# A two-block transformer layer on one core: weight panels as one fp32 product instead of three fp32r products

**Profiler page.** The page is one execution under the profiler, slowest core; times in us unless marked ns, Lnnn a source line. Parts: engine busy times, 40 slices in busy tenths (PEclk is TensorE's granted clock), DMA queues, the critical chain, the costliest instruction groups (busy, mean ns, idle before and its releaser), DMA issues.

```text
span 3366.5 us, 37934 instructions
## 1 busy us (share of the span) xinstructions
PE 2421.2 (72%) x14596; PEld 2000.0 (59%) x14596; DVE 2813.5 (84%) x3429; ACT 1011.6 (30%) x1570; POOL 1311.9 (39%) x1054
## 2 busy tenths in 40 slices
PE   8778999999999999998989999067036620004444
PEld 8768999997888888887989889022012210001111
DVE  7798877889887888898678867994999989997777
ACT  1413444345645454455545553001000000000000
POOL 6452111113110110122000112675867778886663
PEclk7789999999999999999999999589568865556677
DMA  9526978887897997895553347999999999999997
GB/s 386 201 58 245 345 274 315 329 304 283 307 331 268 328 325 278 324 319 194 179 188 126 128 154 263 411 410 427 427 427 427 427 426 425 427 428 427 427 427 324
DMA packets 224364, 1070.78 MB, mean 318 GB/s; under 512 B 24568, under 2 KB 30712, under 8 KB 158264
## 3 DMA queue, kind: packets, MB, share of 16 engines
q0 software_dynamic: 120480, 706.53, 52.3%
q1 hardware_dynamic: 103704, 361.82, 30.2%
HBM read 1062.75 MB, written 3.67 MB: 317 GB/s over the span
## 4 chain that ended last, share of the span: by engine, by line
PE 48%; DMA 19%; DVE 15%; POOL 12%; issue 5%; ACT 2%; SPq 0%; DVEq 0%; POOLq 0%; ACTq 0%
PE ps L640 47%; DMA wide<-in_up,idx_t 10%; POOL wide L1906 4%; POOL wide_b L1906 3%; DMA raws<-in_up,idx_t 2%; POOL raws L1906 2%; DMA a_raws<-in_ada 2%; DMA raws<-in_down,idx_t 2%; DVE wide L2763 2%; DVE raws_r L1922 1%; DVE a_acc L1946 1%; DVE wide_b L2763 1%; DVE raws L2763 1%; POOL a_acc L1906 1%; DMA wide_b<-in_up,idx_t 1%
## 5 line engine op out<-in xcount | busy, mean ns | idle before, releaser
L640 PE MATMUL ps<-opa_both,w_hi 128*128 128x256 f32 (+1 forms) x5024 | 1154.4, 318 | 39.5 <-DVE raws_r L1922 14.4
L1922 DVE TENSOR_TENSOR raws_r<-raws,w_hi 128x1024 fp32r<-128x1024 f32 x607 | 733.6, 1234 | 194.3 <-ACT w_hi L1259 191.4
L640 PEld LDWEIGHTS ps<-opa_both,w_hi 128*128 128x128 f32 x5024 | 832.9, 194 | 104.6 <-issue 32.8
L640 PE MATMUL ps<-opa_both,raws_r 128*128 128x256 f32 x3152 | 884.6, 285 | 0.0
L1259 ACT ACTIVATE w_hi<-raws 128x1024 fp32r<-128x1024 f32 x607 | 637.4, 1057 | 617.4 <-PE ps L640 368.2
L640 PEld LDWEIGHTS ps<-opa_both,raws_r 128*128 128x128 f32 x3152 | 609.9, 193 | 7.7
L640 PE MATMUL ps<-wide,mix 128*128 128x512 f32 x328 | 196.0, 753 | 538.2 <-DMA wide<-in_up,idx_t 538.1
L640 PE MATMUL ps<-opb_both,w_hi 128*128 128x512 f32 (+1 forms) x1952 | 572.0, 360 | 8.4 <-DVE raws_r L1922 6.9
L1772 POOL DMA_DIRECT2D a_raws<-in_ada x320 | 170.3, 533 | 984.6 <-DVE a_acc L1946 817.6
L640 PEld LDWEIGHTS ps<-wide,mix 128*128 128x128 f32 x328 | 75.7, 243 | 657.3 <-issue 631.6
L640 PE MATMUL ps<-opb_both,raws_r 128*128 128x256 f32 x1616 | 442.8, 282 | 0.0
(11 more groups left out here) (456 smaller groups left out, 3073.1 us busy)
## 6 DMA issues: line engine op xcount, KB each, us to landing
raws<-in_w SPq DMA_DIRECT2D x607, 512.0 KB, 4.6
a_raws<-in_ada POOLq DMA_DIRECT2D x320, 512.0 KB, 5.8
a_raws<-in_ada SPq DMA_DIRECT2D x28, 512.0 KB, 7.7
raws<-in_ada SPq DMA_DIRECT2D x24, 512.0 KB, 8.3
acts<-in_ada SPq DMA_DIRECT2D x12, 512.0 KB, 7.5
x_res<-in_xT SPq DMA_DIRECT2D x1, 2048.0 KB, 12.5
out<-x_res SPq DMA_DIRECT2D x2, 1024.0 KB, 24.2
wide<-in_up,idx_t POOLq DMA_INDIRECT x112, 28.4
```

The lines of the kernel that those rows point to most:

```text
L640: return nc.tensor.matmul(out, lhs, rhs, start=start, stop=stop)
L1922: TT(w_lo[p % RAW].rearrange("p b n -> p (b n)"), raw[p % RAW], w_hi[p % HI][:, :, :].rearrange("p b n -> p (b n)").bitcast(F32), ALU.subt ...
```

**Old kernel.**

| | before |
|---|---|
| measured time | 3370.82 us (3370.72 to 3374.98) |
| span of the profiled execution | 3366.5 us |
| busy: PE, PEld | 2421.2 us (72%), 2000.0 us (59%) |
| busy: DVE, ACT, POOL | 2813.5 us (84%), 1011.6 us (30%), 1311.9 us (39%) |
| DVE subtraction of the panels (L1922) | 607 times 1234 ns, 733.6 us |
| ACT copy of the panels (L1259) | 607 times 1057 ns, 637.4 us |
| chain of waits that ended last | PE 48%, DMA 19%, DVE 15%, POOL 12%, issue 5%, ACT 2% |
| DMA | 1070.78 MB, mean 318 GB/s |
| DMA in slice 5 of 40 (336 to 421 us) | busy 9 tenths, 345 GB/s |
| DMA in slices 27 to 39 (from 2188 us) | busy 9 tenths, 410 to 428 GB/s; PE clock granted 4 to 8 tenths and 9 in one slice |

**Task.**

```python
def first_block(x, c, ...):      # modulation from c @ w_ada; then
    # u, q, k, v, gates = norm(x) @ w_in    (2048 x 8192)
    # state space branch on u, attention on q, k, v
    # x += gate * (merge of both branches) @ w_out
    # x += gate * relu(norm(x) @ w_ff1)**2 @ w_ff2     (2048 x 8192 x 2048)

def second_block(x, c, ...):     # modulation from c @ ada_w; then
        h = rms_norm_2(x, norm_mix_g[l]) * (1 + sc1[:, None]) + sh1[:, None]
        x = x + gt1[:, None] * hybrid_mixer(...)           # h @ w_in_2, attention and an LRU, @ w_out_2
        h = rms_norm_2(x, norm_ffn_g[l]) * (1 + sc2[:, None]) + sh2[:, None]
        x = x + gt2[:, None] * peer_ffn(h, peer_wq[l], peer_keys[l], peer_down[l], peer_up[l])

def peer_ffn(h, wq, keys, down, up):
    # 8 heads x 16 chosen of 16384 experts for each token: 128 rows of down and 128 of up a token
    act = gelu(jnp.einsum('td,thkd->thk', x_c, down[e_c])) * g_c
    return jnp.einsum('thk,thkd->td', act, up[e_c])
```

**Change tried.** Every panel is multiplied as it lands, in plain fp32: eight products of 256 columns, one for each block. The fp32r copies of the panels, of the operands and of the compressed blocks are gone, and with them the ScalarE and VectorE work that made them and the sums of the two halves of a bank. The space goes to four more landing buffers (ten in all) and to an own place for the merged operand. TensorE waits for the panel's landing itself. The gather's slots are the same 14 pieces in another order.

```diff
-RAW, HI, AHEAD = 6, 4, 3
+RAW, LANDED = 10, 6
...
             def panel(p, out, rhs, c0, first, last, ready=None):
 
-                hi, lo = w_hi[p % HI], w_lo[p % RAW]
-                pe.wait_ge(S["lo"], p + 1)
+                pe.wait_ge(land[p % RAW], landed(p))
                 for b in range(8):
                     if ready and c0 + b in ready[2]:
                         pe.wait_ge(S[ready[0]], ready[1] + ready[2][c0 + b] + 1)
-                    mm(out, hi[:, b, :], rhs[0][:, c0 + b, :], first and b == 0, False)
-                    mm(out, hi[:, b, :], rhs[1][:, c0 + b, :], False, False)
-                    m = mm(out, lo[:, b, :], rhs[0][:, c0 + b, :], False, last and b == 7)
+                    m = mm(out, w[p % RAW][:, b, :], rhs[c0 + b], first and b == 0, last and b == 7)
                 m.then_inc(S["panel"], 1)
...
-                    nc.scalar.activation(w_hi[p % HI][:, :, :].rearrange("p b n -> p (b n)"), raw[p % RAW],
-                                         ACT.Copy).then_inc(S["hi"], 1)
...
-                    act.wait_ge(S["panel"], done)
-                    if n >= 2:
-                        act.wait_ge(S["hid"], n - 1)
-                    nc.scalar.activation(mix[:, n % 2, :], ps[:, j % 4, T:2 * T], ACT.Copy).then_inc(S["fhalf"], 1)
...
+                    act.wait_ge(S["panel"], halves(PAN["ff"] + 64 * q, j, q == 0)[1] + 1)
+                    nc.scalar.activation(mix[:, n % 2, :], ps[:, j % 4, 0:T], ACT.Relu).then_inc(S["fsum"], 1)
+                    act.wait_ge(S["fsum"], n + 1)
+                    nc.scalar.activation(opb[j], mix[:, n % 2, :], ACT.Square).then_inc(S["hid"], 1)
...
-                    TT(w_lo[p % RAW].rearrange("p b n -> p (b n)"), raw[p % RAW],
-                       w_hi[p % HI][:, :, :].rearrange("p b n -> p (b n)").bitcast(F32),
-                       ALU.subtract).then_inc(S["lo"], 1)
...
-                    rest_to(done + AHEAD)
                     dve.wait_ge(S["panel"], done)
-                    link(STT(x_res[:, j, :], ps[:, j % 4, 0:T], modcol(gate, 1, j), x_res[:, j, :], ALU.mult, ALU.add))
-                    STT(x_res[:, j, :], ps[:, j % 4, T:2 * T], modcol(gate, 1, j), x_res[:, j, :], ALU.mult,
+                    STT(x_res[:, j, :], ps[:, j % 4, 0:T], modcol(gate, 1, j), x_res[:, j, :], ALU.mult,
                         ALU.add).then_inc(S["freed_d"], 1)
```

More of the change, by code:

```diff
@@ L244, with landed, emptied @@
 PLACES = [q % 12 if q < 48 else (0, 1, 2, 3, 10, 11)[q % 6] for q in range(64)]
-BEFORE = PLACES.count(HALVES)
+BEFORE = [PLACES.count(HALVES + r) if r < LANDED else 0 for r in range(RAW)]
+def landed(p):
+    return 16 * (BEFORE[p % RAW] + p // RAW + 1)
+def emptied(slots):
+    return max(p for p in range(STREAM) if p % RAW in slots) + 1
 USE = [PLACES[:q + 1].count(PLACES[q]) for q in range(64)]
@@ L319 @@
 DOTTED = 8
-RING = (3, 7, 8, 9, 10, 0, 1, 4, 5, 11, 2, 6, 12, 13)
-EMPTY = {3: STREAM - 3, 7: STREAM - 2, 8: STREAM - 2, 9: STREAM - 2, 10: STREAM - 2, 4: STREAM - 1, 5: STREAM - 1,
-         11: STREAM - 1, 2: STREAM, 6: STREAM, 12: STREAM, 13: STREAM}
+RING = (9, 10, 11, 0, 1, 6, 2, 3, 7, 8, 4, 5, 12, 13)
+EMPTY = {**{2 + i: emptied((2 * i, 2 * i + 1)) for i in range(5)}, 7: STREAM - 2, 8: STREAM - 2, 12: STREAM, 13: STREAM}
 SLOT = [(0, 1, SLOTS)[n % 3] if n < FIRST else RING[(n - FIRST) % SLOTS] for n in range(4 * PICKS)]
@@ L346 @@
 SEMS = """
-small xload rload bload land0 land1 land2 land3 land4 land5 aland0 aland1 aland2 aland3 aland4 aland5 bland0 bland1 bland2 bland3 hi lo panel freed_a freed_d init csl ada adan adaf part ypart rsq
-adaps adacol sq ss mean rs nt nh op chain_v chain_p chain_a par ang waves bf ab k0 k0c bt btc cs cx vmm wdone prod
-ymm yadd yg ghi glo gmul msig mterm hid fhalf fsum ffc line_ps line line_out bias vt vtc sc sm ex pn tp ptc pv ov
+small xload rload bload land0 land1 land2 land3 land4 land5 land6 land7 land8 land9 aland0 aland1 aland2 aland3 aland4 aland5 bland0 bland1 bland2 bland3 panel freed_a freed_d init csl ada adan adaf part ypart rsq
+adaps adacol sq ss mean rs nt op chain_v chain_p chain_a par ang waves bf ab k0 k0c bt btc cs cx vmm wdone prod
+ymm yadd yg gmul msig mterm hid fsum line_ps line line_out bias vt vtc sc sm ex pn tp ptc pv ov
 uop gn zsq zss zmean zrs zy zsw0 zsw1 zrot blkd lsig lsq lgel gsig rnn kcc ksq kss kmean krs kcd vcc vctp vctc
-vtt2 vtc2 gtt gtc csc cmx cex cpn cpt ptct ysq yss yrs yy yhi yop hft hfc scc eix g1 gg used
+vtt2 vtc2 gtt gtc csc cmx cex cpn cpt ptct ysq yss yrs yy hft hfc scc eix g1 gg used
 gat0 gat1 gat2 gat3 gat4 gat5 gat6 gat7
@@ L431, in build @@
         sb("spacer", [P, 136])
[L432 to L436, removed]
+        raws = sb("raws", [P, LANDED, PW])
         a_raws = sb("a_raws", [P, HALVES, PW])
@@ L439, in build @@
         a_acc = sb("a_acc", [P, HALVES, PW])
-        place = a_raw + raw
+        place = a_raw + [raws[:, i, :] for i in range(LANDED)]
         with ExitStack() as late:
             wide = late.enter_context(nc.sbuf_tensor("wide", [P, 6, D], F32))
-        w_hi = [sb(f"w_hi{i}", [P, 8, P], F32R) for i in range(HI)]
-        opa_both = sb("opa_both", [P, DC, 2, T], F32R)
-        opa_hi, opa_lo = opa_both[:, :, 0, :], opa_both[:, :, 1, :]
+        raws_b = sb("raws_b", [P, RAW - LANDED, PW])
+        raw = [raws[:, i, :] for i in range(LANDED)] + [raws_b[:, i, :] for i in range(RAW - LANDED)]
+        w = [r.rearrange("p (b n) -> p b n", b=8) for r in raw]
+        opa_t = sb("opa", [P, DC, T])
+        merged = sb("merged", [P, DC, T])
+        opa = [opa_t[:, c, :] for c in range(DC)]
         acts = sb("acts", [P, 32, T])
@@ L459, in build @@
             wide_b = over_b.enter_context(nc.sbuf_tensor("wide_b", [P, 4, D], F32))
-        opb_both = sb("opb_both", [P, DC, 2, T], F32R)
-        opb_hi, opb_lo = opb_both[:, :, 0, :], opb_both[:, :, 1, :]
+        sb("lower", [P, 2, D])
+        opb_t = sb("opb", [P, DC, T])
+        opb = [opb_t[:, c, :] for c in range(DC)]
         def flat(ap):
@@ L492, in build @@
         u_buf, r_buf = raw16[:, 0:8, :], raw16[:, 8:16, :]
+        yrow = [acts[:, k, :] if k < 8 else u_buf[:, k - 8, :] for k in range(DC)]
         i_buf, q_buf = acts[:, 20:28, :], acc16[:, 5:13, :]
@@ L498, in build @@
         blk = [flat(acts[:, i:i + 4, :])[:, 0:960] for i in (10, 16)]
-        opb_flat = opb_both[:, :, :, :].rearrange("p k x t -> p (k x t)")
-        blk_both = [opb_flat[:, 2048 * i:2048 * i + 1920].rearrange("p (l x m) -> p l x m", l=32, x=2) for i in range(2)]
         turn_of = [acc16[:, 2 * i:2 * i + 2, :] for i in range(2)]
@@ L504, in build @@
         pct = wide_b[:, 3, :].rearrange("p (u q) -> p u q", u=16)
-        turned = [acc16[0:60, 15, i * P:(i + 1) * P] for i in range(2)]
+        turned = [acc16[0:30, 15, i * P:(i + 1) * P] for i in range(2)]
         pc = acc16[:, 13, :].rearrange("p (u n) -> p u n", u=16)
@@ L534, in build @@
         land = [S[f"land{i}"] for i in range(RAW)]
-        aland = [S[f"aland{i}"] for i in range(HALVES)] + land + [S["aland4"], S["aland5"]]
+        aland = [S[f"aland{i}"] for i in range(HALVES)] + land[0:LANDED] + [S["aland4"], S["aland5"]]
         bland = [S[f"bland{i}"] for i in range(HALVES)]
@@ L602, in _ @@
             load_first(5)
-            for j in range(16):
-                if j == 4:
+            for p in range(LANDED, RAW + 16):
+                if p == RAW + 4:
                     sp.wait_ge(S["op"], 8)
                     sp.dma_start(c_x, a["c_x"]).then_inc(S["cx"], 16)
-                load_w(RAW + j)
+                load_w(p)
             sp.wait_ge(S["line"], 1)
@@ L648, in panel, with linear @@
                         pe.wait_ge(S[ready[0]], ready[1] + ready[2][c0 + b] + 1)
-                    mm(out, hi[:, b, :], rhs[0][:, c0 + b, :], first and b == 0, False)
-                    mm(out, hi[:, b, :], rhs[1][:, c0 + b, :], False, False)
-                    m = mm(out, lo[:, b, :], rhs[0][:, c0 + b, :], False, last and b == 7)
+                    m = mm(out, w[p % RAW][:, b, :], rhs[c0 + b], first and b == 0, last and b == 7)
                 m.then_inc(S["panel"], 1)
[L654 to L673, removed]
+            def linear(p0, g0, rhs, groups=16, ready=None, beat=None, swapped=False, sums=None, between=None):
                 def half(j, x):
[L677 to L680, removed]
                     panel(halves(p0, j, swapped)[x], ps[:, j % 4, 0:T], rhs, 8 * x, x == 0, x == 1,
@@ L954, in merge_term @@
                 panel(PAN["merge"] + 6 * n + 4 + g, ps[:, 4 * (n % 2) + 2 + g, 0:T], opb, 8 * g, True, True)
-            pe.wait_ge(S["glo"], 2)
+            gated = [acts[:, j, :] for j in range(8)]
+            pe.wait_ge(S["yg"], 8)
             for n in range(8):
@@ L959, in _ @@
                 wait_freed(pe, GRP["head0"] + 1 + n if n < 2 else g - 4)
-                panel(PAN["glu"] + n, ps[:, g % 4, 0:T], opb, 8, True, True)
+                panel(PAN["glu"] + n, ps[:, g % 4, 0:T], gated, 0, True, True)
```

(195 more changed lines are left out.)

159 lines of the change are left out of this document (26 added, 133 removed), and 2 rows, old and new, of the table FREED.

**Effect.** Run time went up by 8.4%.

| | before | after |
|---|---|---|
| measured time | 3370.77 us (3370.37 to 3374.98, 4 runs) | 3652.51 us (3652.24 to 3653.66, 4 runs) |
| ratio | 1 | 1.0837 (95% interval 1.0822 to 1.0852) |
| span of the profiled execution | 3366.5 us | 3651.8 us |
| busy PE, DVE, ACT | 2421.2, 2813.5, 1011.6 us | 2744.9, 1970.5, 323.4 us |

The kernel became 8.4% slower. VectorE was relieved of 843 us and ScalarE of 688 us, and the span still grew by 285 us.

What follows compares the result with a forecast made beforehand. The prediction took TensorE as pacing 330 to 1700 us, with bytes bounding most of it after the change, and the gather bounding the tail: 3371 - 295 - 110 - 30, about 2935 us; predicted 2930 us, range 2810 to 3060 us.

Steps and rivals of the forecast that it cites:

- Eight plain fp32 products of 512 columns start 0.44 us apart: Panel price read from the trace: 0.22 us estimated at 256 columns, so a panel falls from 2.8 to about 1.8 us.
- TensorE sets the pace between about 330 and 1700 us: Kernel before, 330 to 1700 us: TensorE busy for 97 to 98% of the stages shown, at nearly full granted clock.
- the bytes would take over: Stages 330 to 840 and 960 to 1700 us: at about 385 GB/s bytes need 410 and 535 us, not 510 and 740.
- the 364 MB that the prediction counted: Bytes moved: 158 MB in the stages from 330 to 840 us and 206 MB in that from 960 to 1700 us.
- The removed copies and subtractions (the splits): Before 330 us: 30 us expected to be saved from the removed splits.
- 150 panels behind 1700 us: Stage from 1700 to 2000 us and query panels behind it: up to 150 us, about 110 left by VectorE's own chains.
- the tail, bound by the gather, keeps its time: From 2150 us: the gather at a DMA share of 0.99, keeping its 1216 us.
- The way to a slower kernel that the prediction named: TensorE, waiting for panels, gets half its clock; panels take 3.5 us, kernel about 3790 us; slower by over 0.2%: chance 0.03.

**Why the prediction was wrong.**

The main cause of the slowdown is the price of a plain fp32 product. One product of 256 columns stands in the trace as two matmul records of 0.216 us, 0.432 us in all, while the three fp32r products of a block took 0.353 us before. So each panel of eight blocks went from 2.82 to 3.45 us, and 607 panels would add 382 us; the profiled execution grew by 285 us, since other parts of the change gave the rest back. When only the plain fp32 products of the changed kernel were exchanged for three one-pass products a block (the upper 16 bits of both operands read as bf16, one record of 0.113 us each), it took 3222.91 us instead of 3652.51 us.

- The step that failed was "Eight plain fp32 products of 512 columns start 0.44 us apart". The row that it was read from (eight records of 512 columns at 2701.73 us, in the tail of the kernel before) is headed as eight products where the rows are listed too; it holds four. The trace of the kernel before held what was needed to see it. In its tail each gathered row set that TensorE works off gets one diagonal weight tile (made by ScalarE), and TensorE multiplies it into four banks. The first row below is from the groups of ScalarE and counts these tiles; the others, from the rows of the tile `mix` on PE, count the records. Both are of the kernel before.

```profile
L1745 ACT ACTIVATE mix<-con,a_raws 128x128 f32<-128x128 f32 x89 | 35.4, 401 | 639.4 <-PE ps L640 626.4 <-DVE a_raws L2803 13.0
```

```profile
L640 PE MATMUL ps<-wide,mix x328: 592/593/1193, 2203.6 to 3336.3; 128*128 128x512 f32 x164
L640 PE MATMUL ps<-wide_b,mix x208: 592/593/1193, 2209.8 to 3349.3; 128*128 128x512 f32 x104
L640 PE MATMUL ps<-raws,mix x112: 592/593/1193, 2228.2 to 3274.5; 128*128 128x512 f32 x112
...
L640 PE MATMUL ps<-a_acc,mix x64: 592/592/1191, 2223.3 to 3200.2; 128*128 128x512 f32 x64
```

  89 tiles into four banks are 356 products; the records are 328, 208, 112 and 64, together 712, exactly two for each. With 0.44 us for a record of 512 columns, a product of 256 columns (two records of half the columns) costs 0.44 us and a panel 3.5 us, longer than the 2.8 us of before. That one factor of two is the main part of the way from a forecast of 440 us saved to 282 us lost: with half the blocks left out, which gives panels close to the predicted length, the changed kernel took 2838.83 us.
- The Trainium skill says the same from the other side: its page "FP8 and Floating Point Precision", section "TensorE Precision Notes", gives true fp32 four passes through the array. The traces agree: 0.432 us against 0.113 us for a product that is one record is a factor of 3.8. The three fp32r products of before, 0.353 us together, cost about three such records, so four passes against three would have named the slower side.
- That TensorE sets the pace between about 330 and 1700 us was right, and this is why a dearer product showed at once. After the change it was busy for all of the 740 us from 960 to 1700 us.
- That the bytes would take over with panels of about 1.8 us, loaded at 385 GB/s, was right in kind and off in size. With half the blocks left out a panel took 1.73 us, and the kernel 2838.83 us, 91 us below the forecast of 2930 us. DMA then moved 419 GB/s. At that rate the 364 MB that the prediction counted would need 76 us less, an estimate that covers most of the 91 us.
- The removed copies and subtractions (the splits) were put at 30 us before 330 us. That size fits as far as it can be seen: the first sum of the two branches, 78 panels in, started at 475.6 us before and 491.7 us after, while 78 longer panels alone would have put it at 525 us, so 33 us had come back by then. Over the whole kernel the removed splits, the removed waits and the ten landing buffers together were worth some 84 us, measured with the one-pass products: 145 us below the kernel before, less 61 us for panels that were 0.10 us shorter. In the changed kernel 97 us came back, 85 us of them outside the feed-forward, where TensorE had had more idle time: before the change 73 of the 746 us ahead of the output projection's first addition, but 12 of the 746 us of the feed-forward. Loading only six panels ahead left the changed kernel at 3652.55 us, so the four more buffers have no part in its 97 us; which of the removed splits and waits is worth how much was not taken apart.
- The prediction put 150 panels behind 1700 us, with 110 us saved. In the kernel before only 109 panel copies start after 1700 us (81 up to 2000 us and 28 behind), so some 40 of these panels were also counted in the stage from 960 to 1700 us. From the operand of the second block on, which comes at 1573 us in the kernel before and has 151 panels behind it, the kernel lost 46 us (39.9 us up to the last operand ahead of the queries, 6.5 us behind it), by the same price of a product.
- That the tail, bound by the gather, keeps its time was right: from the last operand ahead of the queries to the end 1375.4 us before and 1381.9 us after.
- The way to a slower kernel that the prediction named, TensorE at half its clock, did not occur: after the change the granted clock was 0.97 to 1.00 between 330 and 2150 us. That a panel did come near the 3.5 us of that scenario is luck: it came from the two records of a product.

**What to carry to other kernels.**

Before a row of matmul records becomes a price, count the records of a known piece of work (tiles times banks, or panels times blocks) and compare that with the products in the program: one instruction of the program may be two records. Plain fp32 in place of three fp32r products was a loss here because TensorE set the pace (0.432 against 0.353 us for a block of 256 columns): the work taken from the engines that had cut the operands apart did not make up for it. Relief of engines that do not set the pace, here 843 us of VectorE and 688 us of ScalarE, came back as about 100 us at most.

**What the hardware showed that was not expected.**

- A plain fp32 product of 256 columns is two records of 0.216 us each, at a granted clock of 1.00. At 128 columns a record takes 0.112 us. So it is the columns that are paid for, and cutting each product in two cost only 0.12 us a panel. A one-pass product of bf16 operands with 256 columns is one record of 0.113 us: each of the two fp32 records takes about twice as long for the same columns.
- Weight loads of fp32 panels have a mean of 190 to 193 ns in the profile, and in the kernel with products of 128 columns they still follow one another every 0.112 us. Their busy time, 99.9% of the window from 480 to 840 us there, was not what set the time of the kernel with products of 256 columns: twice the loads cost 68 us of 3720 us. The window:

```profile
480.00:840.00 360.00, 360.00 (x3230) 359.80 (x3229) 118.27 (x166) 14.59 (x36) 37.96 (x72) 1.00 0.71 252
```

- Panels and modulation weights (4 KB to a partition) together reached 419 GB/s when TensorE stopped holding them back, almost the gather's 427 GB/s with rows of 8 KB; in the kernel before no slice of 84 us between 336 and 2104 us showed more than 345 GB/s.
